# A decoder step: loading the compression weight once, with copies across partitions, and state transposes between the products

**Trace summary.** The page is one execution under the profiler, slowest core; times in us unless marked ns, Lnnn a source line. Parts: engine busy times, 40 slices in busy tenths (PEclk is TensorE's granted clock), DMA queues, the critical chain, the costliest instruction groups (busy, mean ns, idle before and its releaser), DMA issues.

```text
span 1816.8 us, 43051 instructions
## 1 busy us (share of the span) xinstructions
PE 1649.1 (91%) x19124; PEld 1210.1 (67%) x19124; DVE 383.6 (21%) x842; ACT 264.3 (15%) x606; POOL 137.5 (8%) x198
## 2 busy tenths in 40 slices
PE   7869999799999899999888699879997999999982
PEld 5668998577777688666557455469554569845541
DVE  2999002200000200556532110000000000000002
ACT  2001002100000011454530210100010100001011
POOL 0272000030000000203300100000000000000001
PEclk9989999899999999899998799999998999999997
DMA  7965555595457361659966399998999998989995
GB/s 226 239 173 162 188 188 209 154 382 182 132 219 269 125 132 63 263 186 296 332 153 243 143 357 395 390 391 319 356 342 402 382 398 318 338 307 361 395 390 197
DMA packets 274188, 485.94 MB, mean 267 GB/s; under 512 B 32880, under 2 KB 149498, under 8 KB 273368
## 3 DMA queue, kind: packets, MB, share of 16 engines
q1 hardware_dynamic: 244096, 396.72, 63.2%
q0 software_dynamic: 13120, 45.15, 7.1%
q10 hardware_dynamic: 16792, 41.35, 6.6%
HBM read 450.52 MB, written 40.98 MB: 271 GB/s over the span
## 4 chain that ended last, share of the span: by engine, by line
PE 47%; issue 44%; DMA 3%; ACT 3%; DVE 2%; ACTq 1%; another core or an unknown queue 1%; POOL 0%; POOLq 0%; DVEq 0%
PE ps L1549 15%; PE ps L1605 9%; PE ps L1699 5%; PE ps L1721 2%; DMA arena<-in_conv_w_pw 2%; PE ps L1886 2%; PE ps L1744 2%; PE ps L1805 1%; PE ps L1897 1%; PE ps L1953 1%; PE ps L1518 1%; PE ps L1801 1%; ACT arena L951 1%; PE ps L1836 1%
## 5 line engine op out<-in xcount | busy, mean ns | idle before, releaser
L1549 PE MATMUL ps<-arena 128*128 128x288 f32 x1216 | 303.0, 413 | 6.4 <-DMA arena<-in_conv_w_pw 4.6
L1549 PEld LDWEIGHTS ps<-arena 128*128 128x128 f32 x1216 | 234.8, 194 | 73.3 <-DMA arena<-in_conv_w_pw 5.1
L2099 PE MATMUL ps<-arena 128*32 128x256 f32 x4224 | 247.9, 387 | 20.5 <-DMA arena<-in_moe_w_up 19.4
L2099 PEld LDWEIGHTS ps<-arena 128*32 128x32 f32 x4224 | 136.0, 111 | 113.3 <-issue 30.2
L1605 PE MATMUL ps<-arena 64*64 64x128 f32 x4096 | 159.5, 312 | 19.0 <-DMA arena<-in_cmp_w 13.0
L1605 PEld LDWEIGHTS ps<-arena 64*64 64x64 f32 x4096 | 155.4, 248 | 22.9 <-DMA arena<-in_cmp_w 13.4
L2046 PE MATMUL ps<-arena 128*128 128x128 f32 x1408 | 159.3, 276 | 6.5 <-DMA arena<-in_moe_w_gate 6.5
L2046 PEld LDWEIGHTS ps<-arena 128*128 128x128 f32 x1408 | 159.0, 193 | 7.4 <-issue 7.4
L2133 PE MATMUL ps<-arena 128*32 128x256 f32 x2640 | 149.3, 380 | 13.5 <-DMA arena<-in_moe_w_down 13.5
L1466 DVE TENSOR_TENSOR arena<-arena,ps 64x256 f32<-64x256 f32 (+2 forms) x66 | 32.5, 492 | 499.5 <-ACT arena L1024 499.5
L2133 PEld LDWEIGHTS ps<-arena 128*32 128x32 f32 x2640 | 82.7, 109 | 75.7 <-DMA arena<-in_moe_w_down 20.0
(11 more groups left out here) (347 smaller groups left out, 1347.1 us busy)
## 6 DMA issues: line engine op xcount, KB each, us to landing
arena<-in_moe_w_gate SPq DMA_DIRECT2D x88, 1024.0 KB, 13.6
arena<-in_moe_w_up SPq DMA_DIRECT2D x88, 1024.0 KB, 12.3
arena<-in_moe_w_down SPq DMA_DIRECT2D x88, 1024.0 KB, 12.1
arena<-in_cache_kv SPq DMA_DIRECT2D x176, 256.0 KB, 5.5
arena<-in_cache_kv POOLq DMA_DIRECT2D x80, 256.0 KB, 7.3
xg_scratch<-arena POOLq DMA_DIRECT2D x26, 512.0 KB, 18.4
arena<-in_conv_w_pw SPq DMA_DIRECT2D x12, 1024.0 KB, 12.0
arena<-in_ffn_w_gate SPq DMA_DIRECT2D x11, 1024.0 KB, 12.1
```

The lines of the kernel that those rows point to most:

```text
L1549: ins = mm(dst, w[:, k, c * P:(c + 1) * P], rhs[:, k, :], start=(k == 0), stop=(k == KD - 1))
L2099: ins = mm(ps[quarter(j), bk, 0:2 * P], XeT[:, k, quarter(g)], pair[m][k], start=(k == 0), stop=(k == KD - 1), skip_group_check=True)
```

**Timings so far.**

| | us |
|---|---|
| median of 3 runs | 1818.33 |
| lowest, highest | 1815.42, 1819.12 |
| profiled execution, its own time | 1818.53 |
| profiled execution, span | 1816.8 |
| TensorE (PE) busy | 1649.1 (91%) |
| ScalarE (ACT) busy | 264.3 (15%) |
| VectorE (DVE) busy | 383.6 (21%) |

**Task.**

```python
def conv_module(xn, prefix, w1, b1, wdw, bdw, lng, lnb, w2, b2):
    u = xn @ w1 + b1
    u = u[..., :D_MODEL] * jax.nn.sigmoid(u[..., D_MODEL:])
    full = jnp.concatenate([prefix, u], axis=1)
    ...

def compress(rows, pos_emb, w1, w2):
    B, L, KVH, dh = rows.shape
    nc = L // BLOCK
    blk = rows.reshape(B, nc, BLOCK, KVH, dh) + pos_emb[None, None, :, None, :]
    flat = jnp.transpose(blk, (0, 1, 3, 2, 4)).reshape(B, nc, KVH, BLOCK * dh)
    return jax.nn.silu(flat @ w1) @ w2
```

**Patch.** The compression weight of each kind is loaded once instead of twice, in pieces of 8 rows of 128 values (4 KB) to each of 64 partitions: the lower half of the partitions gets d = 0 to 31, the upper half d = 32 to 63, both at places 0 to 31. ScalarE then copies each half to the other half's places 32 to 63, so the upper partitions hold the order rotated by 32, and the products index it that way. The first kind's load stands in SyncE's queue behind the fifth ring weight with no wait of its own, the second kind's behind the eighth. The state transposes go between the four products of the first unit, their evictions ahead of the norm's square root on ScalarE, and the norm's sums follow the unit.

```diff
+        def first_weight(eng, kvi):
+
+            w = a["cmp_w1"][kvi].rearrange("(l d) h -> l d h", d=HD)
+            for d in range(0, 32, 8):
+                for r in range(2):
+                    eng.dma_start(w1d[64 * r:64 * r + 64, kvi, d:d + 8], w[:, 32 * r + d:32 * r + d + 8])\
+                       .then_inc(sem(f"w1_in{kvi}"), 16)
...
-            weights(2, 8)
+            weights(2, RING)
+            first_weight(sp, 0)
+            weights(RING, 8)
             sp.wait_ge(sem("vec_mm"), 1)
             sp.wait_ge(sem("prefix_mm"), KD)
-            for kvi in range(2):
-                sp.dma_start(w1d[64:, kvi], a["cmp_w1"][kvi].rearrange("(l d) h -> l d h", d=HD)).then_inc(sem("w1_in"), 16)
+            first_weight(sp, 1)
...
-            norm(0, 7)
             for c in range(KD):
                 act.wait_ge(sem("prefix_mm"), c + 1)
                 sc.activation(fullS[:, c, :, 0:CW - 1].rearrange("p (a b) r -> p a b r", a=2),
                               ps[:, 5 + c % 2, 0:240].rearrange("p (a b r) -> p a b r", a=2, b=4), ACT.Copy)\
                   .then_inc(sem("prefix_ev"), 1)
+            norm(0, 7)
+
+            def weight_shared(kvi):
+
+                act.wait_ge(sem(f"w1_in{kvi}"), 8 * 16)
+                for r in range(2):
+                    own, other = slice(64 * r, 64 * r + 64), slice(64 - 64 * r, 128 - 64 * r)
+                    sc.activation(w1d[own, kvi, 32:HD], w1d[other, kvi, 0:32], ACT.Copy).then_inc(sem("w1_shared"), 1)
...
                 ins.then_inc(sem("gate_act"), 1)
+                if u in (0, 2):
+                    weight_shared(u // 2)
                 if u == 0:
                     act.wait_ge(sem("vec_mm"), 1)
                     for kvi in range(2):
-                        act.dma_start(w1d[0:64, kvi], a["cmp_w1"][kvi].rearrange("(l d) h -> l d h", d=HD))\
-                           .then_inc(sem("w1_in"), 16)
...
-            def prefix_sums():
-
-                pe.wait_ge(sem("ones"), 1)
-                norm_sums(0, acc, 7)
-                pe.wait_ge(sem("in_state"), 2 * 16)
-                for c in range(KD):
-                    if c >= 2:
-                        pe.wait_ge(sem("prefix_ev"), c - 1)
-                    for j in range(2):
-                        ins = tr(ps[:, 5 + c % 2, 120 * j:120 * j + 120], scn[0:120, j, c * P:(c + 1) * P], ident[0:120, 0:120])
-                    ins.then_inc(sem("prefix_mm"), 1)
+            def prefix(c):
+
+                if c >= 2:
+                    pe.wait_ge(sem("prefix_ev"), c - 1)
+                for j in range(2):
+                    ins = tr(ps[:, 5 + c % 2, 120 * j:120 * j + 120], scn[0:120, j, c * P:(c + 1) * P], ident[0:120, 0:120])
+                ins.then_inc(sem("prefix_mm"), 1)
...
                         ins = linear(w, c, ps[:, bk + off + c, 0:T], xnT)
-                    ins.then_inc(slot_used, 1)
+                        if c:
+                            ins.then_inc(slot_used, 1)
+                        if u == 0:
+                            pe.wait_ge(sem("in_state"), 2 * 16)
+                            prefix(2 * (off // 2 * 2 + c))
+                            prefix(2 * (off // 2 * 2 + c) + 1)
                 if u == 0:
-                    prefix_sums()
-
-            pe.wait_ge(sem("w1_in"), 8 * 16)
+                    pe.wait_ge(sem("ones"), 1)
+                    norm_sums(0, acc, 7)
+
+            pe.wait_ge(sem("w1_in"), 4 * 16)
+            pe.wait_ge(sem("w1_shared"), 4)
...
                             ins = mm(ps[64 * kvi:64 * kvi + 64, 2 * (b % 2) + r, 0:P], x[rows, kvi, :, d],
-                                     w1d[rows, kvi, d, :], start=(d == 0), stop=(d == HD - 1), skip_group_check=True)
+                                     w1d[rows, kvi, (d + 32 * r) % HD, :], start=(d == 0), stop=(d == HD - 1),
+                                     skip_group_check=True)
```

More of the change, by code:

```diff
@@ L1635, in _ @@
                         rows = slice(64 * kvi, 64 * kvi + 64)
-                        ins = mm(ps[32 * j:32 * j + 1, 6 + kvi, 0:P], posd[rows, d:d + 1], w1d[rows, kvi, d, :],
+                        ins = mm(ps[32 * j:32 * j + 1, 6 + kvi, 0:P], posd[rows, d:d + 1], w1d[rows, kvi, (d + 32 * kvi) % HD, :],
                                  start=(i == 0), stop=(i == HD // 4 - 1), skip_group_check=True)
```

**Estimate beforehand.** TensorE was taken to set the time where the change acts. Removing its two weight waits, 4.64 + 12.97 = 17.6 us, less 1 us for the second page batch, gave 1801.5 us, range 1796 to 1811 us.

**Effect.** Faster: a run takes 1.1% less time than it did.

The changed kernel takes 1797.99 us (median of 4 runs, 1794.8 to 1801.44) against 1818.12 us (4 runs) for the kernel before: a ratio of 0.9893, with a 95% interval of 0.9874 to 0.9911. That is 20.1 us less. The profiled execution has a span of 1795.5 us against 1816.8 us.

The account below looks back on a forecast made before the run.

Parts of the forecast that it names:

- both waits: TensorE's waits for the eighth pointwise weight and the compression weight; both would go, 4.64 + 12.97 = 17.6 us.
- the earlier load: The first half of the compression weight would be sent much earlier; no gain of its own was given.
- 4 MB less traffic: Weight traffic falls from 8 MB to 4 MB; the eighth pointwise weight comes in time, products end near 91.7 us.
- the second page batch: Issued when the products end, landing by 115.3 us, after the first compression's 112.2 us; little or no loss, 1 us taken off.
- The copies on ScalarE: Four added copies of 64x4096 elements, estimated at 4.1 us each from a 128x1024 activation of 1,023 ns.
- The second pair: ScalarE's last two copies could start after the third gate, 76.4 us, and end near 85 to 90 us, before TensorE asks.
- The transposes: The state transposes keep their work; nothing was counted for them.
- The rival: Weight's second half still lands near 109 us, then two copies, 8.2 us, block TensorE: about 1826 us; chance of slower 0.06.

**Why the prediction was right, and where it was short.**

**The main cause, as measured.** TensorE no longer waits for weights in the first stage. Before, it lost 4.64 us to the eighth pointwise weight and 12.97 us to the compression weight; after, its list of waits names neither. The compression starts at 88.90 instead of 109.35 us, 20.45 us earlier, and the median fell by 20.1 us (1818.12 to 1797.99 us). Later stages shifted with it: the products behind the compression start at 282.09 instead of 303.15 us, and the spans differ by 21.3 us.

**The mechanism of the forecast held.** It said that half the bytes would let both waits go. With only the upper copy made on ScalarE, and the other loads at their old places, the kernel took 1801.58 us against 1819.14 us, and the compression followed the products at 92.94 us without a wait. Of the 4.64 us wait for the eighth pointwise weight 1.76 us were left in that run, so half the bytes alone do not quite remove it; in the changed kernel, which also loads early and in small pieces, it is gone.

**What it held for necessary was not.** The forecast named the earlier load, but laid the gain on 4 MB less traffic. With 8 MB loaded at the new places, in pieces that alternate between the two halves of the partitions, the kernel took 1798.77 us. With the same 8 MB at the same places, one half after the other, it took 1813.96 us; alternating at the old places, 1811.76 us; cut into 4 KB pieces at the old places, 1815.13 us. The change holds two remedies, each enough for about the whole gain: half the bytes, and an early place together with alternating halves. What they share is that the loads no longer outlast the pointwise products by more than 1.11 us. The stretch before 43 us had room: the DMA share in 18 to 43 us was 0.68 before and 1.08 after (busy us and count of PE, PEld, DVE, ACT, POOL; granted clock; DMA share; GB/s; first before, then after).

```profile
18.00:43.00 25.00, 24.14 (x99) 18.08 (x98) 4.07 (x6) 4.51 (x11) 0.00 (x0) 1.00 0.68 205
```

```profile
18.00:43.00 25.00, 25.00 (x102) 19.33 (x102) 1.21 (x4) 5.22 (x13) 0.00 (x0) 1.00 1.08 265
```

**The size was short by 3.5 us.** The forecast time was 1801.5 us, the measured one 1797.99. The sum had 4.64 + 12.97 = 17.6 us less 1 us for the second page batch, which from 1818.33 us gives 1801.7. The 95% interval of the ratio, 0.9874 to 0.9911, reaches from 1795.2 to 1801.9 us, so the medians alone do not show the forecast too high. One trace of each kernel gives 20.45 us at the start of the compression:

| term | forecast | measured (us) |
|---|---|---|
| wait for the eighth pointwise weight | 4.64 | 4.64 |
| products behind that wait, at a lower clock | none | 1.97 |
| wait for the compression weight | 12.97 | 12.97 |
| start of the second unit (43.05 to 42.25) | none | 0.80 |

The remaining 0.07 us is overlap at the edges. Of the 0.80 us, 0.34 us were there when the first unit started (18.55 and 18.21 us). The 1 us for the second page batch lies behind the start of the compression, and no loss shows there: from its start to the next products the compression took 193.80 us before and 193.19 us after. The 1.97 us was the term left out: TensorE's clock fell to a mean of 0.61 for 4.34 us behind the wait, so all 192 products of the last three units took 53.33 - 4.64 = 48.69 us before, with the wait taken off, and 46.72 us after. The row was there to be read: 32 products in 9.72 us are 304 ns each, against 244 ns for the 160 before the wait.

**The copies on ScalarE.** They were estimated at 4.1 us each and took 3.62 us. The second pair waited 1.65 us for the weight and ended at 86.26 us, inside the 85 to 90 us of the forecast, 2.6 us ahead of TensorE.

**The transposes.** The forecast counted nothing for the state transposes between the first products. With them put back behind the first unit the kernel took 1801.52 us, and its ratio of 0.9886 (0.9855 to 0.9918) cannot be told from that of the changed kernel; in the trace the compression started 1.5 us later, 0.43 us of it already there before the first unit.

**The rival.** The way to a slower kernel, a second half that still lands near 109 us, did not come: it had landed by 79.00 us, when its copies began.

**What to carry to other kernels.**

When TensorE waits for a load at the end of a stage, count all bytes that have to land before that point and compare with stretches where the DMA engines are not busy; here fewer bytes removed the wait, and so did an earlier place once the pieces alternated between the halves of the partitions, but not the earlier place with one half after the other. With one remedy in place the other changed the time by no more than the spread of the runs (1797.99 us with both, 1798.77 and 1801.58 us with one). A load that goes into half of the partitions should be priced by the rate that such loads show in the trace, here 204 to 210 GB/s, and not by that of full-width loads. To such a wait add what the clock cost behind it, read from the first products after it.

**What the runs showed of the hardware.**

Loads into partitions 64 to 127 alone kept the DMA engines busy (share 1.03) and moved 204 GB/s; pieces that alternated between the two halves moved 246 GB/s, 20% more; full-width loads 347 GB/s. That fits the section "Door 1: The DMA port swizzle" of the Trainium skill's page "SBUF — State Buffer", by which 64 partitions reach half of the memory's DMA ports, for at most about 218 GB/s: the trace agrees, with 204 to 210. The same page, under "Can I just issue two DMAs to hit both halves?", gives two such transfers only 6% over one; here, with many pieces queued in turn, it was 20%, and the measurement decides.

After a wait of 4.64 us the granted clock was 0.61 for the next 4.34 us, which cost the 32 products behind it 1.93 us; after 12.97 us it was 0.58 for 5.65 us. A wait of 1.76 us, in the run whose only change was the upper copy made on ScalarE, was followed by 32 products in 8.03 us at a granted clock of 1.00, close to the 7.79 us of an unbroken row.

Copying 64x4096 f32 on ScalarE from one half of the partitions to the other took 3.62 us, or 0.88 ns for each column, less than the 1.0 ns of the 128x1024 eviction out of PSUM that the estimate was taken from.
